# Second block's attention products from operands kept as leading part and rest

## Chip, cores and metric

One core of one Trainium2 chip. The metric is device time in microseconds. The kernel before takes 2527.43 us, the median of 3 runs (2527.28 to 2528.49).

## What is computed

Two transformer blocks, one after the other, over 256 tokens of width 2048, in four-byte floats throughout. The change lies in the attention of the second block alone:

```python
qa, ka = head_rms(q, q_norm_a), head_rms(k, k_norm_a)   # 12 heads of 128, dilated windows, 3 groups of 4
logits = einsum(q, k) * SCALE + bias[bucket(distance)]   # masked
out    = einsum(softmax(logits), v)                      # the three groups are then joined by their log-sum-exp
# 8 further heads (block-sparse attention): the same with q_norm_b, k_norm_b;
# with 256 tokens the only block is the query's own, so it is plain causal attention
```

So there are 20 heads, each with queries, keys and values of 256 tokens by 128. Scores are needed for the first 128 queries against 128 keys and for the second 128 queries against 256 keys: 128 + 256 columns for each head.

## The kernel before, in words

The text calls the engines by the names in the profile. PE multiplies, DVE and ACT read its accumulators and prepare operands, POOL does little, SP issues the loads.

**Large products.** Every weight matrix is split as it arrives. ACT rounds a tile to a shorter form (`whi`, type fp32r, line 1417 in the stage of the change), DVE writes what the rounding left (`wlo`, line 1745), and PE runs three rounded products, leading by leading, leading by rest and rest by leading, into one accumulator. The activations are kept as such a pair too (`hS`, `aS`).

**Attention products of the second block.** These are plain four-byte products. One appears in the records as two weight loads and two MATMULs of the same shape. The attention operands are kept whole: `qk` for queries and keys, `probs` and `probsT` for the probabilities and their transposes, `vN` for the values.

**The stage `in2`.** Its loop over 15 groups makes the queries, keys and values of 20 heads, four 128-wide parts a group. A group has 16 contraction blocks of six 512-column products, and its 8 *points* stand two blocks (12 products) apart. At each point PE, ACT and DVE run the attention steps that are due, in the order of the table `IN2_STEPS` (lines 123 to 146). Then PE goes on with the large products, and at even points ACT and DVE split the next weight unit, four pieces each. The last steps of the table run in the first blocks of the next stage, `mix2`. For head h = 5·it + s the steps are:

- **Q** (ACT 1607, DVE 2096): squares of the group's queries and keys; ACT then copies the values, scaled, into `vN` (1614).
- **R** (DVE 2111): DVE scales the queries and keys in the accumulators of the group into `sq` or `tmp`.
- **B** (PE 1350, ACT 1620, DVE 2117): PE transposes the four halves into `SB[1]` and a score bank. ACT reads the keys with their gain, DVE the queries.
- **S** (PE 1359 and 1360): the scores. DVE adds the bias and takes maxima (1971), ACT does the exponentials (1503).
- **D** (DVE 2147, ACT 1510): reciprocals and scaling of the probabilities.
- **T** (PE 1268): three transposes a head. DVE copies the first two of a group of three, or a single head (2152), and ACT copies the third (1632).
- **O** (PE 1376 and 1377): probabilities by values into `MB`; ACT and DVE then make the pair for `aS` (1636, 2159).

T and O treat three heads together once in each iteration of five heads ("A", s = 0 to 2) and the heads 3 and 4 singly. All of PE's matrix products are recorded under the helper's line 825, and the transposes of the probabilities under 1268.

**Waits.** Each engine runs its list in order. B on PE waits for R's end (`ev_done`), for the previous head's queries and keys, and for all copies of turned probabilities issued so far (`copied2`), since those banks are used again. S waits for the head's queries and keys, and O for `copied2`. PE's large products of a new group wait for the R of two groups before, and those of a new weight unit for its split.

## Time and profile before

| | |
|---|---|
| median of 3 runs | 2527.43 us |
| the profiled execution | 2528.05 us, of which 2525.7 us are the span of its records |
| PE busy | 2509.0 us (99%), 13440 MATMULs |
| PE's weight loads busy | 2154.7 us (85%), they overlap the products |
| DVE busy | 1706.3 us (68%) |
| ACT busy | 1246.0 us (49%) |
| stage `in2` | about 1106 to 1480 us of the span |
| TensorE's granted clock | 1.00 of full speed in `in2` |

How to read it: busy time is the sum of the recorded lengths of an engine's instructions with overlaps counted once. A MATMUL's recorded end is modelled and overlaps the next one, so costs on PE are read here from the distance between starts. A row of a timeline gives the start in us, the length, the engine, the line, the operation, what it writes and reads, the shape and the count. Where a row stands for several instructions, its shape is that of the first.

### The profile page before, as it was taken

To read this page: it belongs to the slowest core of one execution; us is meant where nothing else is said; L and a number is where in the kernel's file an instruction comes from. 1 tells how busy PE (TensorE), PEld (TensorE's weight loads), DVE (VectorE), ACT (ScalarE), POOL (GpSimd) and SP (SyncE) were. 2 spreads that over 40 slices of the span, in tenths; PEclk is the share of its full clock that TensorE was granted. 3 is DMA by queue.
4 is the path that set the end of the run, shared out by engine and by line. 5 is a ranking of instruction groups with operands and counts; after the bars stand their busy time and mean duration, and the time that the engine had idled before them with its cause. 6 is when DMAs were issued, how large, how long until landed. Compare 5 with 4: busy or idle time off the path is not lost.

```text
span 2525.7 us, 39598 instructions
## 1 busy us (share of the span) xinstructions
PE 2509.0 (99%) x13440; PEld 2154.7 (85%) x13440; DVE 1706.3 (68%) x2701; ACT 1246.0 (49%) x2197; POOL 255.7 (10%) x293
## 2 busy tenths in 40 slices
PE   9999999999999999999999999999999999999999
PEld 7888888888888888888888888888888888888888
DVE  7787789966886788685655555447575575665664
ACT  6666555444444444566556554445453443443442
POOL 0000214410330233100000000001100000000000
PEclk9999999999999999999999999999999999999999
DMA  7455445655555565546555455665465555555554
GB/s 244 159 169 160 163 139 188 201 184 195 186 186 194 188 194 187 196 152 200 178 180 181 154 178 188 189 194 192 159 213 191 195 186 199 184 196 190 186 195 133
DMA packets 187120, 463.75 MB, mean 184 GB/s; under 512 B 17610, under 2 KB 45294, under 8 KB 186990
## 3 DMA queue, kind: packets, MB, share of 16 engines
q1 hardware_dynamic: 186318, 459.91, 55.9%
q0 software_dynamic: 672, 2.11, 0.3%
q8 instruction: 80, 1.31, 0.2%
q14 instruction: 50, 0.41, 0.0%
HBM read 459.81 MB, written 2.14 MB: 183 GB/s over the span
## 4 chain that ended last, share of the span: by engine, by line
PE 86%; DVE 7%; issue 3%; ACT 2%; DMA 1%; DVEq 0%; POOL 0%; ACTq 0%; POOLq 0%; SPq 0%
PE G L825 57%; PE SB L825 26%; DVE wlo L1756 3%; PE MB L825 2%; ACT y L1503 1%; ACT whi L1430 1%; DVE y L1971 1%; DMA raw<-in_in 0%; PE SB L1350 0%; DVE og L2054 0%; DVE wlo L1745 0%; PE SB L1268 0%; DMA raw<-in_up 0%; ACT aS L1581 0%; DVE x L559 0%
## 5 line engine op out<-in xcount | busy, mean ns | idle before, releaser
L1756 DVE TENSOR_TENSOR wlo<-raw,whi 128x1024 fp32r<-128x1024 f32 (+1 forms) x542 | 652.9, 1244 | 81.7 <-ACT whi L1430 70.0
L1430 ACT ACTIVATE whi<-raw 128x1024 fp32r<-128x1024 f32 (+1 forms) x542 | 538.3, 1038 | 108.6 <-PE SB L825 42.8
L825 PE MATMUL SB<-whi,hS 128*128 128x512 f32 x1728 | 544.3, 392 | 0.7 <-DVE hS L2172 0.5
L825 PE MATMUL G<-hS,whi 128*128 128x512 f32 (+1 forms) x2240 | 534.5, 391 | 2.6 <-DVE upb L1879 1.6
L825 PEld LDWEIGHTS G<-hS,whi 128*128 128x128 f32 x2240 | 409.6, 188 | 87.0 <-issue 3.4
L825 PE MATMUL G<-aS,whi 128*128 128x512 f32 (+1 forms) x1952 | 466.8, 390 | 0.6 <-DVE og L1879 0.6
L825 PEld LDWEIGHTS G<-aS,whi 128*128 128x128 f32 x1952 | 357.6, 188 | 69.5 <-DVE og L1879 0.8
L1489 ACT ACTIVATE tmp<-G 128x256 f32<-128x256 f32 x278 | 105.9, 381 | 610.6 <-PE G L825 610.4
L825 PEld LDWEIGHTS SB<-whi,hS 128*128 128x128 f32 x1728 | 324.5, 188 | 68.7 <-DVE hS L2172 1.2
L1753 DVE TENSOR_TENSOR wlo<-raw,whi 128x1024 fp32r<-128x1024 f32 (+1 forms) x216 | 246.5, 1182 | 201.0 <-ACT whi L1427 200.4
L825 PE MATMUL SB<-wlo,hS 128*128 128x512 f32 x864 | 336.3, 389 | 0.0
L1427 ACT ACTIVATE whi<-raw 128x1024 fp32r<-128x1024 f32 (+1 forms) x216 | 210.2, 1020 | 254.7 <-PE SB L825 205.3
L825 PEld LDWEIGHTS G<-hS,wlo 128*128 128x128 f32 x2208 | 281.5, 191 | 10.3 <-DVE hS L2172 0.4
L825 PE MATMUL G<-hS,wlo 128*128 128x256 f32 x2208 | 285.1, 283 | 0.0
L825 PEld LDWEIGHTS G<-aS,wlo 128*128 128x128 f32 x1928 | 247.4, 191 | 10.5 <-DVE aS L2058 0.4
L825 PE MATMUL G<-aS,wlo 128*128 128x256 f32 x1928 | 252.2, 283 | 0.4 <-DVE aS L2058 0.2
L825 PE MATMUL G<-whi,hS 128*128 128x512 f32 x704 | 228.2, 395 | 0.0
L1745 DVE TENSOR_TENSOR wlo<-raw,whi 128x512 fp32r<-128x512 f32 x240 | 149.9, 688 | 64.0 <-ACT whi L1417 63.9
L825 PEld LDWEIGHTS SB<-wlo,hS 128*128 128x128 f32 x864 | 162.3, 188 | 33.0
L1417 ACT ACTIVATE whi<-raw 128x512 fp32r<-128x512 f32 x240 | 132.7, 631 | 58.3 <-PE G L825 28.0
L825 PEld LDWEIGHTS G<-whi,hS 128*128 128x128 f32 x704 | 132.2, 188 | 27.0
L825 PE MATMUL G<-wlo,hS 128*128 128x512 f32 x352 | 137.2, 390 | 0.0
(217 smaller groups left out, 1909.7 us busy)
## 6 DMA issues: line engine op xcount, KB each, us to landing
raw<-in_up SPq DMA_DIRECT2D x304, 512.0 KB, 4.5
raw<-in_dn SPq DMA_DIRECT2D x160, 512.0 KB, 4.4
raw<-in_in SPq DMA_DIRECT2D x192, 256.0 KB, 3.5
raw<-in_in SPq DMA_DIRECT2D x64, 512.0 KB, 4.6
raw<-in_out SPq DMA_DIRECT2D x64, 512.0 KB, 4.4
raw<-in_mix SPq DMA_DIRECT2D x64, 512.0 KB, 4.1
raw<-in_dn SPq DMA_DIRECT2D x64, 448.0 KB, 4.0
raw<-in_mix SPq DMA_DIRECT2D x32, 384.0 KB, 3.8
```

What stands on the lines that cost most here:

```text
L825: return pe.matmul(o, w, m, start=start, stop=stop, skip_group_check=half_first)
L1417: act.activation(dst[:, :, part, :], raw8[:, IN2_SLOT(j), :].rearrange("p (k n) -> p k n", k=KPG), ACT.Copy).then_inc(hi_done, 1)
L1427: act.activation(group_weights(whi, slot, half, depth(st, k)), group_raw(h0 % RAW_SLOTS, depth(st, k)), ACT.Copy).then_inc(hi_done, 1)
L1430: act.activation(whi[:, slot, a * P:b * P], raw[:, h0 % RAW_SLOTS, 0:(b - a) * P], ACT.Copy).then_inc(hi_done, 1)
L1489: act.activation(tmp[:, st.bank(p), :], accumulator(st, it, p)[:, T:], ACT.Copy, scale=scale).then_inc(tmp_done, 1)
L1503: end = act.activation(probs[s][:, cols], probs[s][:, cols], ACT.Exp, bias=nm[:, m, n:n + 1], accum_out=den[:, s, n:n + 1])
L1745: dve.tensor_tensor(l_w[:, :, part, :], raw8[:, IN2_SLOT(j), :].rearrange("p (k n) -> p k n", k=KPG), h_w[:, :, part, :].bitcast(F32), ALU ...
L1753: dve.tensor_tensor(group_weights(wlo, slot, half, depth(st, k)), group_raw(h0 % RAW_SLOTS, depth(st, k)), group_weights(whi, slot, half, ...
L1756: dve.tensor_tensor(wlo[:, slot, a * P:b * P], raw[:, h0 % RAW_SLOTS, 0:(b - a) * P], whi[:, slot, a * P:b * P].bitcast(F32), ALU.subtract ...
L1971: end = dve.tensor_tensor_reduce(probs[s][:, o], bank[:, o], m, 1.0, LOWEST, ALU.add, ALU.max, mx[:, s, n:n + 1])
```

## The change

Scores and outputs of the second block are each made of three rounded products in place of one plain product. For this the operands are kept as leading part and rest:

- queries and keys: `parts2` with four 256-column tiles for each of two heads. ACT rounds both (one read more than before), and DVE takes the rest of both by `scalar_tensor_tensor` (before: one `tensor_scalar` for the queries). DVE's two instructions wait for ACT's.
- values: ACT's copy is rounded into `values_hi`, and at the head of step R, DVE writes `values_lo`, two instructions of 128 columns for each value part of the group.
- turned probabilities: ACT rounds all heads, and DVE subtracts for all heads; each subtraction waits for ACT's rounding of the same head.
- the untransposed probabilities take three buffers (`prob5`, head number modulo 3) where they took five.

```diff
@@ PE, step S
-                    pe.wait_ge(hn_done, h + 1)
-                    pe.wait_ge(hn_k, h + 1)
-                    mm(bank[:, 0:P], qk[s][:, 0:P], qk[s][:, T:T + P], True, True)
-                    mm(bank[:, P:P + T], qk[s][:, P:T], qk[s][:, T:2 * T], True, True).then_inc(scores2, 1)
+                    pe.wait_ge(hn_done, 2 * h + 2)
+                    q_h, q_l, k_h, k_l = qk(h)
+                    for o, qs, n in ((bank[:, 0:P], slice(0, P), P), (bank[:, P:P + T], slice(P, T), T)):
+                        mm(o, q_h[:, qs], k_h[:, 0:n], True, False)
+                        mm(o, q_h[:, qs], k_l[:, 0:n], False, False)
+                        end = mm(o, q_l[:, qs], k_h[:, 0:n], False, True)
+                    end.then_inc(scores2, 1)
@@ PE, step O
                     pe.wait_ge(copied2, q + 1)
-                    pe.wait_ge(copied2_third, it + 1)
                     for s in ss:
-                        mm(MB[:, 0:T], vN[:, s, 0, :], probsT[s][:, 0:T], s == ss[0], False)
-                        end = mm(MB[:, P:T], vN[:, s, 1, :], probsT[s][:, T:T + P], False, s == ss[-1])
+                        t_h, t_l = turned_hi[s], turned_lo[s]
+                        mm(MB[:, 0:T], v_hi(s, 0), t_h[:, 0:T], s == ss[0], False)
+                        mm(MB[:, 0:T], v_hi(s, 0), t_l[:, 0:T], False, False)
+                        mm(MB[:, 0:T], v_lo(s, 0), t_h[:, 0:T], False, False)
+                        mm(MB[:, P:T], v_hi(s, 1), t_h[:, T:T + P], False, False)
+                        mm(MB[:, P:T], v_hi(s, 1), t_l[:, T:T + P], False, False)
+                        end = mm(MB[:, P:T], v_lo(s, 1), t_h[:, T:T + P], False, s == ss[-1])
@@ ACT, step B
-                    act.activation(qk[s][:, T:], in2_scores(5 * it + s)[:, 0:T], ACT.Copy, ...).then_inc(hn_k, 1)
+                    act.activation(q_h, SB[1][:, 0:T], ACT.Copy, scale=...).then_inc(hn_q, 1)
+                    act.activation(k_h, in2_scores(h)[:, 0:T], ACT.Copy, scale=...).then_inc(hn_k, 1)
@@ ACT, step T
-                elif name == "TA":
-                    act.wait_ge(turned2, 3 * it + 1)
-                    act.activation(probsT[2], turn_bank(it, 2)[:, 0:384], ACT.Copy).then_inc(copied2_third, 1)
+                elif name in ("TA", "T3", "T4"):
+                    b, ss = GROUP[name[1]]
+                    act.wait_ge(turned2, 3 * it + b + 1)
+                    for s in ss:
+                        act.activation(turned_hi[s], turn_bank(it, s)[:, 0:384], ACT.Copy).then_inc(turned_hi_done, 1)
@@ DVE, step R
                     dve.wait_ge(tmp_done, ST["in2"].t(0, it) + 1)
+                    for c, h, part in in2_parts(it):
+                        if part < 2:
+                            continue
+                        for half in range(2):
+                            dve.scalar_tensor_tensor(v_lo(h % HEADS_IT, half), in2_acc(it, half)[:, c * P:(c + 1) * P],
+                                                     rs[:, half:half + 1], v_hi(h % HEADS_IT, half).bitcast(F32),
+                                                     ALU.mult, ALU.subtract)
@@ DVE, step B
-                    dve.tensor_scalar(qk[s][:, 0:T], SB[1][:, 0:T], ..., ALU.mult).then_inc(hn_done, 1)
+                    dve.wait_ge(hn_q, h + 1)
+                    dve.scalar_tensor_tensor(q_l, SB[1][:, 0:T], ..., q_h.bitcast(F32), ALU.mult, ALU.subtract).then_inc(hn_done, 1)
+                    dve.wait_ge(hn_k, h + 1)
+                    dve.scalar_tensor_tensor(k_l, in2_scores(h)[:, 0:T], ..., k_h.bitcast(F32), ALU.mult, ALU.subtract).then_inc(hn_done, 1)
@@ DVE, step T
-                    dve.wait_ge(turned2, 3 * it + b + 1)
-                    for s in ss[:2]:
-                        end = dve.tensor_copy(probsT[s], turn_bank(it, s)[:, 0:384])
+                    for s in ss:
+                        dve.wait_ge(turned_hi_done, 5 * it + s + 1)
+                        end = dve.tensor_tensor(turned_lo[s], turn_bank(it, s)[:, 0:384], turned_hi[s].bitcast(F32), ALU.subtract)
                     end.then_inc(copied2, 1)
```

Loads, large products, the table of steps and the first block are as before.

## Rows read from the trace of the kernel before

**Rows 1.** The page: engines' busy time (share, instructions); one costly group (busy, mean ns)

```profile
PE 2509.0 (99%) x13440; PEld 2154.7 (85%) x13440; DVE 1706.3 (68%) x2701; ACT 1246.0 (49%) x2197; POOL 255.7 (10%) x293
...
L825 PE MATMUL G<-hS,wlo 128*128 128x256 f32 x2208 | 285.1, 283 | 0.0
```

**Rows 2.** Busy time, 1300 to 1400 us: PE, PEld, DVE, ACT, POOL; clock, DMA

```profile
1300.00:1400.00 100.00, 100.00 (x472) 83.51 (x472) 57.80 (x143) 59.08 (x165) 4.97 (x4) 1.00 0.56 180
```

**Rows 3.** PE around one head's scores: start, length, operation, count

```profile
1151.63 0.39 PE L825 MATMUL G<-wlo,hS 128*128 128x512 f32 x1
...
1152.10 0.82 PE L825 MATMUL SB<-heads 128*128 128x128 f32 x4
...
1152.98 0.40 PE L825 MATMUL SB<-wlo,hS 128*128 128x512 f32 x1
```

**Rows 4.** PE around the outputs of one group of three heads

```profile
1191.46 2.13 PE L825 MATMUL MB<-y,vN 128*128 128x256 f32 x12
1193.43 0.60 PE L1350 MATMUL SB<-cs,tmp 128*128 128x128 f32 x4
```

**Rows 5.** PE in the first block: rounded products of 512 and of 256 columns

```profile
897.68 4.47 PE L825 MATMUL G<-hS,whi 128*128 128x512 f32 x19
901.99 1.72 PE L825 MATMUL G<-hS,wlo 128*128 128x256 f32 x13
```

**Rows 6.** PE weight loads around four products of one column each

```profile
1134.02 0.64 PEld L825 LDWEIGHTS SB<-cs,y 128*128 128x128 f32 x4
1134.58 0.19 PEld L825 LDWEIGHTS G<-whi,hS 128*128 128x128 f32 x1
```

**Rows 7.** PE weight loads after four transposes; the last two are rounded

```profile
1161.26 0.19 PEld L825 LDWEIGHTS SB<-whi,hS 128*128 128x128 f32 x1
1161.37 0.19 PEld L825 LDWEIGHTS SB<-wlo,hS 128*128 128x128 f32 x1
```

**Rows 8.** Groups by shape, 1134 to 1520 us: count, busy, mean ns, idle before

```profile
L2117 DVE TENSOR_SCALAR heads<-SB,gqs 128x256 f32<-128x256 f32 x20 | 9.7, 484 | 10.3 <-PE SB L1350 10.3
L1620 ACT ACTIVATE heads<-SB,pv 128x256 f32<-128x256 f32 x20 | 9.4, 472 | 17.5 <-PE SB L1350 17.1
L2152 DVE COPY y<-SB 128x384 f32<-128x384 f32 x16 | 8.5, 554 | 1.7 <-PE SB L1268 1.7
...
L1971 DVE CUSTOM_DVE_ANT_0 y<-SB,bias 128x256 f32<-128x256 f32 x20 | 8.4, 421 | 0.0
...
L1971 DVE CUSTOM_DVE_ANT_0 y<-SB,bias 128x128 f32<-128x128 f32 x20 | 5.7, 286 | 6.6 <-issue 6.6
...
L1632 ACT ACTIVATE y<-SB 128x384 f32<-128x384 f32 x4 | 2.0, 498 | 0.3 <-PE SB L1268 0.3
```

**Rows 9.** DVE timeline, the last rests of the normed input

```profile
1120.30 1.68 DVE L2172 SCALAR_TENSOR_TENSOR hS<-x,pv,hS 128x256 fp32r<-128x256 f32 x4
```

**Rows 10.** DVE timeline before and after the first head's transposes

```profile
1148.06 0.72 DVE L2111 TENSOR_SCALAR tmp<-SB,rs 128x128 f32<-128x128 f32 x2
...
1151.10 0.48 DVE L2117 TENSOR_SCALAR heads<-SB,gqs 128x256 f32<-128x256 f32 x1
```

**Rows 11.** PE timeline at the first head's transposes

```profile
1148.84 0.66 PE L1350 MATMUL SB<-cs,sq 128*128 128x128 f32 x4
```

**Rows 12.** DVE timeline at the first group's turned probabilities

```profile
1189.83 1.02 DVE L2152 COPY y<-SB 128x384 f32<-128x384 f32 x2
```

**Rows 13.** DVE timeline ahead of head 16 (heads 12 and 17 likewise)

```profile
1433.44 0.73 DVE L2111 TENSOR_SCALAR tmp<-SB,rs 128x128 f32<-128x128 f32 x2
```

**Rows 14.** PE timeline at head 16's transposes

```profile
1434.45 0.60 PE L1350 MATMUL SB<-cs,sq 128*128 128x128 f32 x4
```

**Rows 15.** PE timeline at head 4's transposes

```profile
1211.59 0.63 PE L1350 MATMUL SB<-cs,sq 128*128 128x128 f32 x4 [0.18 <-issue]
```

**Rows 16.** PE timeline at head 15: two turns, outputs, transposes

```profile
1410.82 0.63 PE L1350 MATMUL SB<-cs,tmp 128*128 128x128 f32 x4 [1.11 <-DVE y L2152]
```

**Rows 17.** DVE timeline at head 15

```profile
1410.01 0.56 DVE L2152 COPY y<-SB 128x384 f32<-128x384 f32 x1
```

More of the change, by code:

```diff
@@ L288, in build @@
         x = sb("x", [P, KT, T])
+        at_y = -(-nc.sbuf_base // 32) * 32
         y = sb("y", [P, KT, T])
+        turned5 = nc.alloc_sbuf_tensor_at("turned5", [P, 6, 384], F32R, offset=at_y + 4 * 3 * 384)
         hS = sb("hS", [P, KT, 2 * T], F32R)
@@ L401, in build, with qk @@
         bias_swa = [hb(7), hb(8)]
-        qk = [hb(2 * s, 2 * T) for s in range(5)]
+        def qk(h):
+            return [parts2[:, 4 * (h % 2) + i, :] for i in range(4)]
         ub = [heads[:, i * 258:(i + 1) * 258] for i in range(4)]
@@ L408, in build, with v_hi, v_lo @@
         probsT = [yflat[:, (5 + s) * 384:(6 + s) * 384] for s in range(5)]
+        prob5 = [yflat[:, s % 3 * 384:(s % 3 + 1) * 384] for s in range(5)]
+        turned_hi, turned_lo = ([turned5[:, 2 * (s % 3) + i, :] for s in range(5)] for i in range(2))
+        def v_hi(s, half):
+            return values_hi[:, s, half, :]
+        def v_lo(s, half):
+            return values_lo[:, s, half, :] if s < 4 else values_lo4[:, half, :]
         ident = cs[:, CS["ident"]:CS["ident"] + P]
@@ L462, in build @@
         scores2 = sem("att2_scores")
-        copied2_third = sem("att2_third_copied")
-        hn_sq, hn_mm, hn_ms, hn_pow, hn_done, hn_k = (
-            sem(f"head_norm_{n}") for n in ("sq", "turned", "ms", "pow", "done", "keys"))
+        turned_hi_done = sem("att2_leading_copied")
+        hn_sq, hn_mm, hn_ms, hn_pow, hn_done, hn_q, hn_k = (
+            sem(f"head_norm_{n}") for n in ("sq", "turned", "ms", "pow", "done", "queries", "keys"))
         y_step, sqy, sqa, yg = sem("y_step"), sem("y_squared"), sem("squares_added"), sem("y_gained")
@@ L1364, in step @@
                     for s in ss:
-                        end = turn(turn_bank(it, s), probs[s])
+                        end = turn(turn_bank(it, s), prob5[s])
                     end.then_inc(turned2, 1)
@@ L1613, in step @@
                         for half in range(2):
-                            end = act.activation(vN[:, h % HEADS_IT, half, :], in2_acc(it, half)[:, c * P:(c + 1) * P], ACT.Copy,
+                            end = act.activation(v_hi(h % HEADS_IT, half), in2_acc(it, half)[:, c * P:(c + 1) * P], ACT.Copy,
                                                  scale=rs[:, half:half + 1])
@@ L1618, in step @@
                     s = int(name[1])
-                    act.wait_ge(hn_mm, 5 * it + s + 1)
-                    act.activation(qk[s][:, T:], in2_scores(5 * it + s)[:, 0:T], ACT.Copy, scale=par("ka" if s < 3 else "kb")).then_inc(hn_k, 1)
+                    h = 5 * it + s
+                    act.wait_ge(hn_mm, h + 1)
+                    q_h, _, k_h, _ = qk(h)
+                    act.activation(q_h, SB[1][:, 0:T], ACT.Copy, scale=gqs[:, 0:1] if s < 3 else gqs[:, 1:2]).then_inc(hn_q, 1)
+                    act.activation(k_h, in2_scores(h)[:, 0:T], ACT.Copy, scale=par("ka" if s < 3 else "kb")).then_inc(hn_k, 1)
                 elif name in ("S2", "S3", "S4"):
@@ L2115, in step @@
                     s = int(name[1])
-                    dve.wait_ge(hn_mm, 5 * it + s + 1)
-                    dve.tensor_scalar(qk[s][:, 0:T], SB[1][:, 0:T], gqs[:, 0:1] if s < 3 else gqs[:, 1:2], None,
-                                      ALU.mult).then_inc(hn_done, 1)
+                    h = 5 * it + s
+                    q_h, q_l, k_h, k_l = qk(h)
+                    dve.wait_ge(hn_q, h + 1)
+                    dve.scalar_tensor_tensor(q_l, SB[1][:, 0:T], gqs[:, 0:1] if s < 3 else gqs[:, 1:2], q_h.bitcast(F32),
+                                             ALU.mult, ALU.subtract).then_inc(hn_done, 1)
+                    dve.wait_ge(hn_k, h + 1)
+                    dve.scalar_tensor_tensor(k_l, in2_scores(h)[:, 0:T], par("ka" if s < 3 else "kb"), k_h.bitcast(F32),
+                                             ALU.mult, ALU.subtract).then_inc(hn_done, 1)
                 elif name[0] == "S":
```

28 lines of the change are left out of this document (17 added, 11 removed).

## Prediction

> **What bounds the kernel now.** I read the page first: PE is busy for 2509.0 us, 99% of the span [rows 1]. Whatever lengthens PE's own list, or makes it wait, goes straight into the time; what DVE and ACT gain or lose counts only where PE waits for them. The table by windows says the same of the stage of the change, and how much room the other engines have: from 1300 to 1400 us PE is busy throughout at the full clock, DVE for 57.8 us and ACT for 59.1 [rows 2]. Then the PE timeline, where the reader should look at distances between starts: around one head's scores [rows 3], around the outputs of three heads [rows 4], and in the plain streams of rounded products [rows 5]. Last come the timelines of DVE and PE at the places where PE is nearly late already [rows 10 to 17]. Only one step there makes PE wait for long now, 1.11 us at the transposes of head 15 [rows 16].
>
> A change of up to 0.2% of the time, 5.1 us, is about what a measurement of this kernel can't tell from none.
>
> **PE's own work, before.** Two large products before and after the scores of a head start 1.35 us apart [rows 3]; three large products lie in that distance, at 0.227 us each (19 starts in 4.31 us [rows 5]), so the scores cost 1.35 − 0.68 = 0.67 us. The outputs of three heads take 1193.43 − 1191.46 = 1.97 us, 0.66 a head [rows 4]. The plain products that go cost 20 × (0.67 + 0.66) = 26.6 us.
>
> **PE's own work, after.** Each head has three rounded products of 128 and three of 256 columns for the scores, and the same for the outputs. The trace has the second kind: 13 of 256 columns in 1.72 us, the last recorded at 0.283, so (1.72 − 0.28) / 12 = 0.120 us each [rows 1, 5]. It doesn't have the first, so I bound it. *From below:* 0.227 for 512 columns and 0.120 for 256 make 0.42 ns a column and 0.013 us fixed, which would give 128 columns 0.067 us. *From above:* a plain product costs what is left of the scores, 0.67 for 384 columns, so 0.223 for 128; a rounded product no faster than that is the far end. *Between:* products of one column can't be held up by columns, yet their loads come 0.11 us apart: four of them and the large product they follow fill 1134.58 − 1134.02 = 0.56 us, less 0.227 leaves 0.33 for three [rows 6]. A weight load of 128 columns thus sets a floor of 0.11 us under each product. The floor holds for rounded weights as well: after a row of transposes one rounded load follows the other by 1161.37 − 1161.26 = 0.11 us [rows 7]. Every product here loads its own weights, even where two neighbours use the same. So I take 0.11 us for 128 columns. Scores and outputs then cost 3 × 0.11 + 3 × 0.12 = 0.69 us a head and step, 27.6 us in all: **1.0 us more** than now. Three products in place of four passes sound like a saving of a quarter; half of them are too short to collect it.
>
> The Trainium skill speaks against this floor and for the change: "TensorE: Matmul & The Clock Gate", section "Back-to-back issue gap", gives 81 ns a product in a sustained stream of loads and products of 128 columns. By that, PE's part would be 120 × 0.029 = 3.5 us less than I say. No row shows so short a distance between loads of 128 columns; those here are at 0.11 [rows 6, 7].
>
> **ACT.** It gains one read of 256 columns a head (0.472 us each [rows 8]) and 16 readings of 384 columns (0.498 us each [rows 8]), 17.4 us over some 385 us. It idles 41% of them [rows 2]. Nothing is queued critically behind it: by the steps' table the scores come at least 2.7 us (12 products) after the transposes, and the new chain of two ACT reads and a DVE rest takes about 0.47 + 0.47 + 0.49 = 1.4 us.
>
> **DVE.** Instructions follow each other faster than their recorded lengths. Four rests of 256 columns with a gain take 1.68 us, (1.68 − 0.48) / 3 = 0.40 each [rows 9]. Two of these replace one `tensor_scalar` of 0.484 [rows 8], recorded, some 0.40 in pace: +0.40 a head, hidden where DVE idles. The values' rests are new, 40 of 128 columns. By the pair 421 and 286 ns for 256 and 128 columns [rows 8], half the columns save 0.135, so 0.27 us each; 0.2 and 0.32 are the bounds. The 16 copies of 384 columns (0.554 [rows 8], pace 0.46 since two take 1.02 [rows 12]) become 20 subtractions of the same size. In all about 8 + 11 + 2 = 21 us in 385, which DVE's idle 42% holds on average [rows 2]. It doesn't hold it everywhere, since the values' rests stand at the head of step R, and PE's transposes B wait for R's end. There are two such rests (0.53 us) in most groups, four (1.06) in some. Place by place, with 0.1 us of tolerance since a load may come that much late:
>
> - *Head 0.* R ends at 1148.06 + 0.72 = 1148.78 and the transposes start at 1148.84 [rows 10, 11]: no margin. **+0.5.** Its query rest also ended only at 1151.58 [rows 10], with the scores at 1152.10 [rows 3]; two rests in its place and the shift by 0.53 use that up, **+0.1.**
> - *Heads 12, 16 and 17.* R ends at 1434.17 and the transposes' products start at 1434.45, their load 0.23 earlier [rows 13, 14]; the two others look alike. 0.53 less a margin of 0.15 is 0.4 each: **+1.1.**
> - *Outputs of heads 0 to 2.* The copies end at 1189.83 + 1.02 = 1190.85, and the outputs start at 1191.46, their load 0.23 earlier [rows 4, 12]. Ahead of them come four values' rests (1.06) and a third subtraction (0.46), less a margin of 0.5: **+1.0.**
> - *Head 4.* The transposes already wait for the copy of head 3, 0.18 us of it recorded as idle [rows 15]. Two rests: **+0.5.**
> - *Head 15.* PE waits 1.11 us for the copy of head 14 [rows 16, 17]. Four rests stand ahead of it, 1.06, and ACT's rounding comes first: **+1.2.** Behind this wait stand only large products.
>
> Elsewhere the margins are over 0.7 us for two rests, or DVE idles in between. The waits come to **4.4 us**. PE's queue holds all large products behind them; these go late as one and nothing makes it up, as PE is the bound. If DVE didn't lag, the 4.4 would be nothing. SP and POOL have no new instruction; POOL's power steps come before R and stay. The three-buffer rotation of the probabilities adds no wait that the transposes of later heads did not already have.
>
> **Sum.** 1.0 + 4.4 = 5.4 us on the profiled execution's 2528.05, so 2533.5; the median before is 0.6 lower, so **2532.9 us**, +0.2%, right at the edge of what can be told. My own error in the waits is about 1.5 us either way, and it is skewed upwards, since each of the 64 steps on PE is a place where I may have missed one.
>
> **Rivals.**
>
> *A. Short rounded products are limited by their columns, not by loads: not slower.* Loads would overlap; 0.067 in place of 0.11 takes off 120 × 0.043 = 5.2 us, a little of it lost to longer waits: about 2528.0, no change. For: the loads are recorded under the products. Against: the distance of 0.11 [rows 6, 7]. It decides from a distance of about 0.10 us downwards, where the sum falls clearly under 0.2%. By the 81 ns of the Trainium skill (same page and section) the time would be 2529.4; the trace, with 0.11, doesn't bear that out so far.
>
> *B. Short rounded products run at the plain rate,* 0.223 us. 120 × 0.113 = 13.6 us more, with 1 us of the waits hidden under it: 2545.5. For: the kernel before uses no rounded product under 256 columns, so no row excludes it. Against: the plain one is two records, of two passes each; a single record has nothing to repeat.
>
> *C. DVE absorbs the rests.* If R's new instructions are as short as 0.2 us or the margins larger than the starts show, only PE's part and a third of the waits remain: 2530, no change. Against: the margin of zero at head 0.
>
> *D. DVE falls behind for good,* at each S and T: 0.2 us at 40 places, 2541. Against: 42% idle.
>
> **How the numbers follow.** My forecast has 0.52, A 0.17, B 0.16, C 0.10, D 0.05. The forecast lies between 2531.5 and 2535, and about 0.62 of it above 2532.5 (0.2%). Slower: 0.32 + 0.16 + 0.05 = 0.53. Faster needs A with no new waits, 2522.4 and below: 0.03. Within 0.2%: 0.44. B alone holds 0.16 and the tails as much again, so the range has to reach it: 2528 to 2546.
>
> **What would show it.** Right: starts of rounded products 0.11 apart at 128 columns and 0.12 at 256, and waits of PE's transposes (line of B) for DVE at heads 0, 4, 12, 15, 16 and 17 with some 4 to 6 us in total, one of 1 us at the first outputs. The granted clock stays at full, since no wait is long. Wrong: distances of 0.07 or 0.22 for the short products, or waits under 2 us, or over 10.

## The result

The changed kernel takes **2533.79 us** (median of 15 executions, 2531.72 to 2534.48); the kernel before, measured beside it, 2526.9 us (15, 2526.02 to 2528.49). The ratio is 1.0026, 95% interval 1.0019 to 1.0033: slower by 6.9 us. The lower end of the interval lies just under the 0.2% that the prediction took as the least that can be told, so slower is shown, and slower by more than 0.2% only nearly. The forecast was 2532.9 in a range of 2528 to 2546, with most of the chance on slower.

The profiled execution took 2534.48 us, its span is 2532.7. The page of the profile after, busy time by engine:

```profile
PE 2512.7 (99%) x13520; PEld 2158.7 (85%) x13520; DVE 1725.0 (68%) x2765; ACT 1259.2 (50%) x2233; POOL 256.3 (10%) x293
```

PE has 80 instructions more and is busy 3.7 us longer; the span grew by 7.0. So at least 3.3 us of the loss aren't work of PE but waiting, and part of the 3.7 is work at a lower clock, as shown below. DVE's 19 us and ACT's 13 us more would cost nothing by themselves.

The waits of PE in the stage of the change (1134 to 1534 us), first in the kernel before, then after. Columns: who waits for whom, us in total, times, the longest:

```profile
PE SB L1350 <- DVE y L2152: 1.1, 1, 1.1
PE SB L1350 <- issue: 0.2, 1, 0.2
```

```profile
PE SB L1371 <- DVE turned L2197: 2.9, 2, 2.4
PE MB L848 <- DVE turned L2197: 1.1, 1, 1.1
PE SB L1371 <- DVE tmp L2150: 0.4, 1, 0.4
```

L1371 is the transposes B (heads 4 and 15 in the first line, head 0 in the last), L848 with MB the outputs of the first three heads. 1.3 us of recorded waits became 4.4, at the places named. A wait shorter than the record of the matmul before it isn't listed, which is why heads 12, 16 and 17 are missing; distances between starts show them.

Now the PE timeline. The scores of head 1 after the change, with a `wlo` product on either side, as in [rows 3]:

```profile
1166.49 0.39 PE L848 MATMUL SB<-wlo,hS 128*128 128x512 f32 x1
1166.72 0.40 PE L848 MATMUL SB<-whi,hS 128*128 128x512 f32 x1
1166.95 0.85 PE L848 MATMUL SB<-parts 128*128 128x128 f32 x6
1167.64 0.39 PE L848 MATMUL SB<-whi,hS 128*128 128x512 f32 x1
1167.87 0.40 PE L848 MATMUL SB<-wlo,hS 128*128 128x512 f32 x1
```

From 1166.49 to 1167.87 are 1.38 us with three large products in them, at 0.227 each: 0.70 for the scores, where the kernel before has 0.67 [rows 3]. From the first of the six to the large product behind them are 0.69 us, which is 3 × 0.11 + 3 × 0.12, as forecast. That holds for the row as a whole and not for each start. One by one, the starts after the first come 0.06, 0.11, 0.11, 0.17 and 0.12 us after the one before. It is the weight loads that are evenly spaced. At head 0, six of them and the first behind them (PEld is the engine of weight loads):

```profile
1152.01 0.75 PEld L848 LDWEIGHTS SB<-parts 128*128 128x128 f32 x6 [0.20 <-DVE parts L2161]
1152.69 0.19 PEld L848 LDWEIGHTS SB<-whi,hS 128*128 128x128 f32 x1
```

1152.69 − 1152.01 = 0.68 us for six, 0.11 each, 0.12 for the wide ones. The outputs of the first group, in PE's timeline again:

```profile
1191.38 0.39 PE L848 MATMUL G<-whi,hS 128*128 128x512 f32 x1
1192.89 0.50 PE L848 MATMUL MB<-turned,values_hi 128*128 128x256 f32 x2 [1.11 <-DVE turned L2197]
...
1195.00 0.62 PE L1371 MATMUL SB<-cs,tmp 128*128 128x128 f32 x4
```

They take 1195.00 − 1192.89 = 2.11 us, where they took 1.97 [rows 4], and PE waited 1.11 us for them. Of the 0.14 us, 0.08 is what the three groups of three grow that don't wait; the rest belongs to the wait. Their operands, in DVE's timeline:

```profile
1186.63 1.12 DVE L2138 SCALAR_TENSOR_TENSOR values_lo<-SB,rs,values_hi 128x128 fp32r<-128x128 f32 x4
1187.67 1.36 DVE L2150 TENSOR_SCALAR tmp<-SB,rs 128x128 f32<-128x128 f32 x4
1188.94 2.50 DVE L1777 TENSOR_TENSOR wlo<-raw,whi 128x512 fp32r<-128x512 f32 x4
1191.35 1.48 DVE L2197 TENSOR_TENSOR turned<-SB,turned 128x384 fp32r<-128x384 f32 x3
```

The four rests of the values push everything behind them by 1.04 us (1187.67 − 1186.63), and a third subtraction follows the two, so the last ends at 1192.83, where the copies ended at 1190.85 [rows 12].

At head 0 the first two rests stand in the same way ahead of R, and PE's transposes now show a wait, where [rows 11] have none:

```profile
1146.25 0.60 DVE L2138 SCALAR_TENSOR_TENSOR values_lo<-SB,rs,values_hi 128x128 fp32r<-128x128 f32 x2
1146.77 1.35 DVE L2150 TENSOR_SCALAR sq<-SB,rs 128x128 f32<-128x128 f32 x4
1148.05 0.72 DVE L2150 TENSOR_SCALAR tmp<-SB,rs 128x128 f32<-128x128 f32 x2
```

```profile
1148.82 0.66 PE L1371 MATMUL SB<-cs,sq 128*128 128x128 f32 x4 [0.36 <-DVE tmp L2150]
```

Head 15 is the largest place. DVE's and PE's timelines, to be held against [rows 16, 17]:

```profile
1409.86 1.11 DVE L2138 SCALAR_TENSOR_TENSOR values_lo<-G,rs,values_hi 128x128 fp32r<-128x128 f32 x4
1410.89 1.35 DVE L2150 TENSOR_SCALAR tmp<-G,rs 128x128 f32<-128x128 f32 x4
1412.17 2.48 DVE L1777 TENSOR_TENSOR wlo<-raw,whi 128x512 fp32r<-128x512 f32 x4
1414.58 0.55 DVE L2197 TENSOR_TENSOR turned<-SB,turned 128x384 fp32r<-128x384 f32 x1
```

```profile
1415.27 1.09 PE L1371 MATMUL SB<-cs,tmp 128*128 128x128 f32 x4 [2.36 <-DVE turned L2197]
1416.01 0.78 PE L848 MATMUL SB<-whi,hS 128*128 128x512 f32 x1
1416.58 0.63 PE L848 MATMUL SB<-wlo,hS 128*128 128x512 f32 x1
1417.01 1.05 PE L848 MATMUL SB<-whi,hS 128*128 128x512 f32 x2
```

PE waits 2.36 us in place of 1.11. And something is here that the prediction didn't have: the four transposes last 1.09 us instead of 0.63, and the large products start 0.43 us apart (1416.58 to 1417.01) instead of 0.23. The table by windows gives the reason. Its columns are the window, its length, then busy time of PE, PEld, DVE, ACT and POOL with instructions, the granted clock, the share of DMA, GB/s:

```profile
1414.00:1418.00 4.00, 2.73 (x9) 2.38 (x10) 2.33 (x6) 0.84 (x2) 0.00 (x0) 0.63 0.77 252
1418.00:1422.00 4.00, 4.00 (x18) 3.29 (x17) 0.91 (x2) 1.58 (x3) 0.00 (x0) 0.94 0.01 4
```

The granted clock is below full in both windows; from 1410 to 1414 it is 1.00. At half (1.2 in place of 2.4 GHz), the missing 0.37 × 4 and 0.06 × 4 us stand for some 3.4 us. It fell near the end of PE's wait at head 15: from 1412.90 to 1415.27, the wait, the mean is 0.96, and from 1415.27 to 1418.50 it is 0.50. Before the wait PE was busy throughout.

**Where the growth is.** For every step of the stage I took the distance between the `wlo` product before it and the one after it, less 0.2275 us for each large product between. The 53 steps so seen sum to 43.85 us before and to 50.38 after. The growth, step by step:

| step | growth, us | forecast |
|---|---|---|
| B of head 0; its scores | 0.51; 0.08 | 0.5; 0.1 |
| outputs of heads 0 to 2 | 1.44, of it 0.08 PE's own | 1.0 |
| B of head 4 | 0.39 | 0.5 |
| B of heads 12, 16, 17 | 0.35, 0.35, 0.36 | 0.4 each |
| head 15, turns, outputs and B | 1.85, of it 0.59 from the half clock | 1.2 |
| each of the other scores; other outputs | 0.03; 0.02 to 0.04 a head | 0.02; 0.03 |
| large products behind head 15, at half clock | 0.9, outside the 6.53 of the steps | 0 |

The two shares of the half clock are differences from a second trace of the same kernel without it (the first experiment). From the first large product of the stage to the last product of this kind, near the end of the program, the changed kernel takes 7.56 us more, of which the steps and the half clock give 7.4. The span is only 7.0 longer because this execution reached the stage 0.55 us sooner (first large product at 1105.50, against 1106.05), and that varies from execution to execution.

### The profile page after: what moved, and what is told of

Same layout as the page of the kernel before. It is cut to its first block, busy times and chain, and to the rows that moved or that the text cites. A ratio compares the mean times of both kernels' runs of the same rounds, so it can differ in the third digit from the quotient of the medians.

```text
span 2532.7 us, 39820 instructions
## 1 busy us (share of the span) xinstructions
PE 2512.7 (99%) x13520; PEld 2158.7 (85%) x13520; DVE 1725.0 (68%) x2765; ACT 1259.2 (50%) x2233; POOL 256.3 (10%) x293
## 3 DMA queue, kind: packets, MB, share of 16 engines
q0 software_dynamic: 672, 2.11, 0.3%
## 4 chain that ended last, share of the span: by engine, by line
PE 83%; DVE 9%; ACT 3%; issue 3%; DMA 1%; DVEq 0%; POOL 0%; ACTq 0%; POOLq 0%; SPq 0%
PE G L848 56%; PE SB L848 25%; DVE wlo L1788 3%; PE MB L848 2%; ACT y L1531 1%; DVE wlo L1777 1%; ACT whi L1458 1%; DVE y L2003 1%; DMA raw<-in_in 0%; PE SB L1371 0%; DVE og L2086 0%; DMA raw<-in_up 0%; ACT aS L1609 0%; DVE sq L2150 0%; DVE tmp L2150 0%
## 5 line engine op out<-in xcount | busy, mean ns | idle before, releaser
L848 PE MATMUL SB<-whi,hS 128*128 128x512 f32 x1728 | 543.1, 391 | 0.7 <-DVE hS L2217 0.5
L848 PE MATMUL G<-hS,whi 128*128 128x512 f32 (+1 forms) x2240 | 534.2, 391 | 2.6 <-DVE upb L1911 1.6
L848 PEld LDWEIGHTS G<-hS,whi 128*128 128x128 f32 x2240 | 409.5, 188 | 86.7 <-issue 3.4
L848 PE MATMUL G<-aS,whi 128*128 128x512 f32 (+1 forms) x1952 | 466.7, 390 | 0.6 <-DVE og L1911 0.6
L848 PEld LDWEIGHTS G<-aS,whi 128*128 128x128 f32 x1952 | 357.6, 188 | 69.3 <-DVE og L1911 0.8
L848 PEld LDWEIGHTS SB<-whi,hS 128*128 128x128 f32 x1728 | 325.0, 188 | 68.8 <-DVE hS L2217 1.2
L848 PE MATMUL SB<-wlo,hS 128*128 128x512 f32 x864 | 336.9, 390 | 0.0
L848 PEld LDWEIGHTS G<-hS,wlo 128*128 128x128 f32 x2208 | 281.5, 191 | 10.4 <-DVE hS L2217 0.4
L848 PE MATMUL G<-hS,wlo 128*128 128x256 f32 x2208 | 285.1, 283 | 0.0
L848 PEld LDWEIGHTS G<-aS,wlo 128*128 128x128 f32 x1928 | 247.4, 191 | 10.5 <-DVE aS L2090 0.4
L848 PE MATMUL G<-aS,wlo 128*128 128x256 f32 x1928 | 252.2, 283 | 0.4 <-DVE aS L2090 0.2
L848 PE MATMUL G<-whi,hS 128*128 128x512 f32 x704 | 226.3, 393 | 0.0
L848 PEld LDWEIGHTS SB<-wlo,hS 128*128 128x128 f32 x864 | 162.6, 188 | 32.9
L848 PEld LDWEIGHTS G<-whi,hS 128*128 128x128 f32 x704 | 132.2, 188 | 26.7
L848 PE MATMUL G<-wlo,hS 128*128 128x512 f32 x352 | 137.2, 390 | 0.0
```

The costliest lines, as they stand in the source:

```text
L848: return pe.matmul(o, w, m, start=start, stop=stop, skip_group_check=half_first)
```

## The experiments

Sums of steps are those of the method above, from the profiled execution of each kernel. Medians are compared with those of the kernel before, measured beside them on the same chip: 2526.3 us for the first four rows, 2526.29 for the next four, 2526.25 for the last three, 27 executions each. The two differ by up to 0.9 us, since a time also holds what varies outside the stage.

| kernel | median, us | ratio [95%] | sum of steps |
|---|---|---|---|
| changed kernel again | 2532.74 | 1.0027 [1.0016, 1.0039] | 49.88 |
| rests behind R | 2532.78 | 1.0023 [1.0013, 1.0033] | 49.07 |
| head 15 later | 2530.01 | 1.0016 [1.0007, 1.0025] | 47.20 |
| products alone | 2528.27 | 1.0007 [0.9998, 1.0016] | 45.11 |
| operands alone | 2531.85 | 1.002 [1.0011, 1.0029] | 48.69 |
| new table, rests behind R | 2526.39 | 0.9999 [0.999, 1.0008] | 43.45 |
| before, new table | 2524.54 | 0.9994 [0.9985, 1.0003] | 42.19 |
| short products of 64 columns | 2532.54 (one) | none | 49.73 |
| mixed | 2521.54 | 0.9981 [0.9972, 0.999] | 39.21 |
| mixed outputs alone | 2523.01 | 0.9987 [0.9978, 0.9996] | 40.75 |
| before, new table, again | 2524.62 | 0.9993 [0.9984, 1.0002] | not taken |

### The changed kernel again

No edit: the kernel after once more, to see what in its trace recurs.

> The changed kernel once more, profiled anew. Its first trace has a stretch of 3.4 us at half the granted clock, which starts inside the wait of 2.5 us before head 15's transposes and costs some 1.3 us. Theory W (the wait brings the half clock): it stands at the same place again, or, where this execution escapes it, the span is shorter by about 1.3 us and nothing else moves. Rival (the half clock is chance): it turns up elsewhere or nowhere. The three waits of over 1 us (first outputs, head 15) and head 0's stand in either case: 7 us over the kernel before with the half clock, 5.7 to 6 without.

The median is 2532.74 us. The waits recur to 0.1 us. The half clock doesn't, in the execution that was profiled. The windows from 1410 and from 1414 us:

```profile
1410.00:1414.00 4.00, 1.62 (x14) 1.38 (x13) 4.00 (x9) 1.08 (x3) 0.00 (x0) 1.00 0.67 202
1414.00:1418.00 4.00, 4.00 (x21) 3.33 (x20) 0.88 (x3) 1.36 (x3) 0.00 (x0) 1.00 0.48 150
```

PE is busy for 1.62 of the first 4 us, so here too it waits 2.4 us, and yet the clock stays at 1.00. Step by step the two traces of the same program differ at head 15 alone: 0.59 us less in the step and 0.9 in the large products behind it, 1.5 us. Where the half clock stands is known from traces alone, and two have it: the first, and that of the next experiment, at the same place, with 0.63 from 1414 to 1418 us.

Each execution's own mean clock says how often it happens, since 3.4 us at half clock make 0.999 of 2532. Of the changed kernel's 15 executions, ten have 0.999 and take 2533.3 to 2534.5 us (median 2534.1); five have 1.000 and take 2531.7 to 2532.9 (median 2532.4). The two sets don't overlap. Of the seven here, two have 0.999 (2533.96 and 2534.55), five 1.000 (median 2532.65). The kernel before has 1.000 in all of the 81 executions measured beside the experiments. So the same program has two times 1.7 us apart. The figure has three decimals, so a stretch at half clock of under some 2.5 us (2532 × 0.0005 × 2) would not show in it.

### The values' rests behind R

```diff
@@ DVE, step R
-                    for c, h, part in in2_parts(it):
-                        if part < 2:
-                            continue
-                        for half in range(2):
-                            dve.scalar_tensor_tensor(v_lo(h % HEADS_IT, half), in2_acc(it, half)[:, c * P:(c + 1) * P],
...
                     end.then_inc(ev_done, 1)
+                    for c, h, part in in2_parts(it):
+                        if part < 2:
+                            continue
+                        for half in range(2):
+                            end = dve.scalar_tensor_tensor(v_lo(h % HEADS_IT, half), in2_acc(it, half)[:, c * P:(c + 1) * P],
...
+                    end.then_inc(rests_done, 1)
@@ PE, before the group that overwrites the accumulators
                             pe.wait_ge(ev_done, g - 1 if h else g)
+                            if h >= 2:
+                                pe.wait_ge(rests_done, h - 1)
```

> The values' rests move on DVE from the head of step R to its end and get a semaphore of their own, so that the transposes of a head no longer wait for them; PE's next use of the accumulators does. Theory W: the extra waits of heads 0, 12, 16 and 17 (0.5 and three times 0.35 us) go, 1.5 us, while those at the first outputs, head 4 and head 15 stay, since their copies are queued behind the rests all the same; about 5.5 us over the kernel before. Rival (PE's own longer list is the cost): no change, 7 us over.

The four B of heads 0, 12, 16 and 17 go back to their old length: 0.49 us less at head 0, 0.35 at each of the others. This shows that the rests ahead of R are what PE waited for there. But of head 0's 0.49 nothing is gained: its scores now wait.

```profile
PE SB L849 <- DVE parts L2166: 0.3, 1, 0.3
```

The lines of heads 4 and 15 and of the first outputs stand as they were: the rests still lie ahead of the turned probabilities in DVE's list. In all the steps lose 1.3 us, 0.2 of it at head 15, where the half clock of this execution began a little later; 1.5 were expected, with head 0's. The median doesn't show it, as five of nine executions had the half clock; those with 1.000 alone have a median of 2531.2, against 2532.65 of the changed kernel measured beside it.

### Head 15's transposes two points later

```diff
             begun = max(begun, turned + 2)
+        if h == 15:
+            begun = max(begun, turned + 2)
         scored = begun + (2 if begun % POINTS == 3 else 1)
```

> In the table of steps, head 15's transposes come two points after the transposes of head 14's probabilities, where they stood at the same point. Nothing else is changed. Theory W: the wait of 2.5 us goes and the half clock with it: 2.5 + 1.3 = 3.8 us less than the changed kernel, some 3.2 us over the kernel before. Rival (the half clock is chance): 2.5 us less and the half clock still in some of the profiles. Rival (the wait is only moved): no gain.

The wait of 2.4 us is gone, with the 1.1 us of it that was there before the change:

```profile
PE MB L850 <- DVE turned L2199: 1.1, 1, 1.1
PE SB L1373 <- DVE turned L2199: 0.6, 1, 0.6
PE SB L1373 <- DVE tmp L2152: 0.4, 1, 0.4
```

The half clock is gone too: none of the 11 executions has 0.999. The median is 2530.01, 2.7 us less than that of the changed kernel beside it; the steps are 49.88 − 47.20 = 2.7 us less than in its second trace. Both differences are against executions at full clock, so they are the price of the wait alone; the 3.8 us expected counted the half clock as well. A cut of one wait took the half clock with it, so the clock goes with that wait; that it doesn't go with the rounded products, the next pair of runs shows.

### The products alone, and the operands alone

The first is the kernel before, with each plain product replaced by three equal rounded ones. The rests are left out: all three are products of the leading parts. The outputs are treated like the scores shown. DVE and ACT have the work of before.

```diff
-                    mm(bank[:, 0:P], qk[s][:, 0:P], qk[s][:, T:T + P], True, True)
-                    mm(bank[:, P:P + T], qk[s][:, P:T], qk[s][:, T:2 * T], True, True).then_inc(scores2, 1)
+                    for i in range(3):
+                        mm(bank[:, 0:P], qk[s][:, 0:P], qk[s][:, T:T + P], i == 0, i == 2)
+                    for i in range(3):
+                        end = mm(bank[:, P:P + T], qk[s][:, P:T], qk[s][:, T:2 * T], i == 0, i == 2)
+                    end.then_inc(scores2, 1)
```

> The kernel before, with three rounded products in place of each plain one, all three made with the leading parts (the rests are left out and not computed), so PE's list is that of the changed kernel while DVE's and ACT's are those of before. Theory: short rounded products stand 0.11 us apart, so PE's part is 40 x 0.03 = 1.2 us over the kernel before, with one wait of 1.1 us at head 15 as before. Rival (PE's list is most of the cost): 4 us or more over.

The second is the changed kernel with all its rounding and subtracting, and plain products of the leading parts; the products with the rests are left out, in the outputs as in the scores.

```diff
-                        mm(o, q_h[:, qs], k_h[:, 0:n], True, False)
-                        mm(o, q_h[:, qs], k_l[:, 0:n], False, False)
-                        end = mm(o, q_l[:, qs], k_h[:, 0:n], False, True)
+                        end = mm(o, q_h[:, qs].bitcast(F32), k_h[:, 0:n].bitcast(F32), True, True)
```

> The changed kernel with one plain product in place of each three rounded ones, made from the leading parts alone (the rests are computed as in the changed kernel, but no product reads them). ACT's and DVE's lists are the changed kernel's, PE's that of before. Theory W: all waits stay, so 4.9 us over the kernel before, and 1.3 more in executions with the half clock. Together with the run of PE's list alone (2 us over by the medians, 1.3 by the steps) that makes the whole. Rival (the waits come from PE's longer list as well): under 3 us.

Their waits of PE, the products alone first:

```profile
PE SB L1357 <- DVE yR L2164: 1.1, 1, 1.1
```

```profile
PE SB L1371 <- DVE turned L2191: 3.0, 2, 2.4
PE MB L848 <- DVE turned L2191: 1.2, 1, 1.2
PE SB L1371 <- DVE tmp L2144: 0.4, 1, 0.4
```

The products alone leave the waits of before (the one of 0.2 us too) and lengthen each scores step by 0.03 us and the outputs by 0.02 to 0.04 a head: 1.26 us in all. Their median is 2.0 us over the kernel before, with an interval that takes in no change, so the size rests on the steps. The operands alone have the waits of the changed kernel, to 0.1 us, and cost 4.84 (by the median of their executions at full clock, 2530.22, it is 3.9). The sum, 6.10, stands beside 49.88 − 43.85 = 6.03 us in the second trace of the changed kernel, which has no half clock, and 6.53 − 0.59 = 5.94 in the first. The two parts add up to within 0.2 us, without helping or hurting one another. Six of the 11 executions with the operands alone have the half clock, none of those with the products alone: again it goes with the wait.

### A table without the waits

In the table of steps, the transposes B may not begin at the point of a turn or the one after it (the two after it for the first turn), head 0's scores come a point later, and so do the first outputs.

```diff
     scored = turned = 0
+    turns = []
...
         if s == 3:
             begun = max(begun, turned + 2)
-        scored = begun + (2 if begun % POINTS == 3 else 1)
+        while any(0 <= begun - t < (3 if t == turns[0] else 2) for t in turns):
+            begun += 1
+        scored = begun + (2 if begun % POINTS == 3 or h == 0 else 1)
...
             turned = scored + 4
+            turns.append(turned)
-            out += [(scored + (1 if scored % POINTS == 7 else 2), -1, f"D{of}", it), (turned, 0, f"T{of}", it), (turned + 2, 3, f"O{of}", it)]
+            out += [(scored + (1 if scored % POINTS == 7 else 2), -1, f"D{of}", it), (turned, 0, f"T{of}", it), (turned + (3 if len(turns) == 1 else 2), 3, f"O{of}", it)]
```

With the rests behind R, on the changed kernel:

> The changed kernel with all its waits removed by order alone: the values' rests late as in the second run, and a table in which no head's transposes follow a turn of probabilities by less than two points, the first outputs stand three points after their turn, and the scores of head 0 two after its transposes. Theory W: no wait of PE in the stage but under 0.2 us, no half clock, so the kernel before plus PE's 1.3 us, less the 1.1 and 0.35 us that the kernel before waits itself: 0 over it, 2526 to 2527. Rival (DVE is short of time in general): waits turn up at the new places, 3 us or more over.

And on the kernel before, as it stands:

> The kernel before with that table. It loses its own wait of 1.1 us at head 15 and 0.35 at head 4: 1.5 us under the kernel before, 0.06%, within what a comparison can tell only by the trace. Rival (its short wait is made up elsewhere): no change in the steps' sum.

Neither has a recorded wait of PE in the stage. The window from 1134 to 1534 us of the changed kernel with the new table:

```profile
1134.00:1534.00 400.00, 400.00 (x1950) 335.88 (x1950) 249.49 (x584) 244.49 (x635) 19.32 (x16) 1.00 0.56 179
```

It took 2526.39 us, the time of the kernel before: all the waits were a matter of the order, in the table and in step R. But the table isn't the change's own gain: the kernel before gets 1.7 us out of it too, 2524.54. Between these two, both free of waits, the steps differ by 43.45 − 42.19 = 1.26 us, the same number as with the products alone; their medians differ by 1.85. So with the best order for both the change still loses.

### Short products of 64 columns

The short rounded products of the changed kernel read 64 columns in place of 128; their other 64 columns are left out.

```diff
-                    for o, qs, n in ((bank[:, 0:P], slice(0, P), P), (bank[:, P:P + T], slice(P, T), T)):
+                    for o, qs, n in ((bank[:, 0:64], slice(0, P), 64), (bank[:, P:P + T], slice(P, T), T)):
```

> The changed kernel with its short rounded products cut from 128 to 64 columns (the second half of the keys of the first 128 queries, and 64 of the second 128 queries' outputs over the second half of the values, are left out). If a weight load is the floor, the products still start 0.11 us apart and the steps' sum stays the same to 0.1 us. If columns set the distance, it shrinks by 0.027 us for each of 120 products, 3.2 us.

One execution: 2532.54 us, with the clock at 1.000. Around head 0's scores:

```profile
1151.08 0.88 PE L848 MATMUL SB<-parts 128*128 128x64 f32 x6
1151.80 0.39 PE L848 MATMUL SB<-whi,hS 128*128 128x512 f32 x1
```

The six take 1151.80 − 1151.08 = 0.72 us, and 0.74 at head 0 of the changed kernel, whose operands come late there. In the other heads' scores the step is 0.705 us, against 0.701 with 128 columns; fewer columns at 0.42 ns would have taken 0.08 off. The whole sum of steps, 49.73, is 0.15 us under that of the second trace of the changed kernel, where 3.2 would have gone if columns set the distance. The loads stand as before:

```profile
1151.01 0.75 PEld L848 LDWEIGHTS SB<-parts 128*128 128x128 f32 x6 [0.19 <-DVE parts L2161]
1151.69 0.19 PEld L848 LDWEIGHTS SB<-whi,hS 128*128 128x128 f32 x1
```

Six loads take 1151.69 − 1151.01 = 0.68 us again. What half the columns change is single starts: the second product of a row now comes as little as 0.03 us after the first, and the row's end doesn't move, since the load behind isn't there sooner. So products can start closer than 0.11 us, and the loads, 0.11 us apart, set the pace of the row. Whether that is the length of a load of 128 columns or a fixed distance between any two loads is open: no run here makes a load shorter or leaves one out.

### Mixed products

If a product costs the larger of its columns and its load, in the mean of a row, wide and short blocks want different forms. A plain product is two records; for 128 columns they cost 0.22 us in all, and three rounded ones 0.33. For 256 columns it is 0.44 against 0.36. So this version keeps the three rounded products for the 256-column blocks and goes back to one plain product for the 128-column blocks, on top of the new table and the rests behind R. DVE copies the 128 columns of queries, keys and turned probabilities that have to be kept whole; ACT keeps the values of the second 128 tokens whole, and their rests go.

```diff
@@ PE, step S
+                    mm(bank[:, 0:P], *whole(h), True, True)
-                    for o, qs, n in ((bank[:, 0:P], slice(0, P), P), (bank[:, P:P + T], slice(P, T), T)):
+                    for o, qs, n in ((bank[:, P:P + T], slice(P, T), T),):
@@ PE, step O
-                        mm(MB[:, P:T], v_hi(s, 1), t_h[:, T:T + P], False, False)
-                        mm(MB[:, P:T], v_hi(s, 1), t_l[:, T:T + P], False, False)
-                        end = mm(MB[:, P:T], v_lo(s, 1), t_h[:, T:T + P], False, s == ss[-1])
+                        end = mm(MB[:, P:T], vN[:, s, 1, :], turned_whole[s], False, s == ss[-1])
@@ DVE, step T
-                        end = dve.tensor_tensor(turned_lo[s], turn_bank(it, s)[:, 0:384], turned_hi[s].bitcast(F32), ALU.subtract)
+                        dve.tensor_tensor(turned_lo[s][:, 0:T], turn_bank(it, s)[:, 0:T], turned_hi[s][:, 0:T].bitcast(F32), ALU.subtract)
+                        end = dve.tensor_copy(turned_whole[s], turn_bank(it, s)[:, T:384])
```

> The version without waits (table and late rests), with three rounded products for the 256-column blocks alone, and one plain product for the 128-column blocks, whose operands are kept whole (a second copy of their 128 columns on VectorE). Nothing is left out. By theory M (a product costs the larger of its columns and its weight load, the wide plain one costs 0.44 us, three wide rounded 0.36, the short plain one 0.22, three short rounded 0.33): each head's scores take 0.58 us and its outputs 0.58, where the version without waits has 0.70 and 0.70 and the kernel before 0.67 and 0.67; 20 heads give 4.8 us less than the version without waits, so 2521.5 us or so (2520.5 to 2523), 3 us under the kernel before with the new table. Rival: the change of kind (plain after rounded) costs the PE something of its own, or VectorE's further copies give back a wait at the scores: then the scores' and outputs' steps show over 0.62 us or a wait of VectorE's parts, and the time stays at 2524 or above.

The same for the outputs alone, with the scores as in the kernel before:

> As the mixed version, for the outputs alone; the scores are the plain products of the kernel before. Nothing is left out. Theory M: 0.58 us for a head's outputs and 0.67 for its scores, so 1.8 us less than the kernel before with the new table, 2522.7 us or so (2521.5 to 2524). Rival (as before): over 0.62 us in the outputs' steps, or a wait on VectorE, and 2524 us or more.

And beside them, for comparison on the same chip:

> The kernel before with the new table once more, on the same chip as the two mixed versions, so that they are compared within one call: 2524.5 us (2523.8 to 2525.4 in the run before), ratio 0.9993 to the kernel before.

The mixed version takes **2521.54 us** (2520.33 to 2522.1, 11 executions), ratio 0.9981 with an interval of 0.9972 to 0.999: 4.7 us faster than the kernel before, 11 to 12 faster than the changed kernel. PE's timeline around head 0's scores:

```profile
1152.15 0.39 PE L858 MATMUL SB<-heads 128*128 128x128 f32 x2
1152.29 0.60 PE L858 MATMUL SB<-parts 128*128 128x256 f32 x3
1152.73 0.39 PE L858 MATMUL SB<-whi,hS 128*128 128x512 f32 x1
```

1152.73 − 1152.15 = 0.58 us, where plain products take 0.67 and six rounded ones 0.69 to 0.70. It has no recorded wait of PE in the stage, and its steps sum to 39.21, 2.98 under the kernel before with the new table; the medians differ by 3.1. The outputs alone give 1.44 of that (1.6 by the medians). The medians, 2521.54 and 2523.01, are the 2521.5 and 2522.7 expected to 0.3 us. The steps give somewhat less than expected: 4.24 in place of 4.8 us under the version without waits, and 1.44 in place of 1.8 for the outputs alone. The rival, a cost of going from plain to rounded products, doesn't show.

## Why the prediction was right, and where it wasn't

**The total.** 2532.9 was forecast against a median before of 2527.4, so +5.5. Measured were +6.9. In the executions without the half clock it is 2532.4 against 2526.9: +5.5. That this is the forecast to the tenth is luck: measured a second time it is 2532.65 against 2526.3, +6.35, and the steps at full clock say 6.0, where the prediction's sum was 5.4. Both terms of the sum came out somewhat larger, as below. The mechanism was the right one: PE is the bound, the three short products don't pay, and the values' rests in front of step R make PE late.

**PE's own work.** Forecast 1.0 us, measured 1.26, twice (products alone; the two kernels without waits). The price of 0.11 us for a short rounded product, taken from one-column loads [rows 6] and a pair of rounded loads [rows 7], held for the mean of a row; the difference is 0.01 us a step. The sign given for it, starts 0.11 apart, did not come in that form: the second short product of a row mostly starts 0.06 us after the first, which by the prediction's own words ("distances of 0.07") would have spoken for rival A. The row's sum and the distances of the loads decide. Rival A (limited by columns) fell with the 64-column run. The 81 ns of the Trainium skill ("TensorE: Matmul & The Clock Gate", section "Back-to-back issue gap") don't show here: in these rows loads stand 0.11 us apart, and the row of six takes 0.69 us. Rival B, the plain rate, was wrong by the same rows.

**The waits.** Forecast 4.4, measured 4.84 with the operands alone. The places were all found and no other carried over 0.1 us. Head 15 without the half clock is 1.26, against 1.2. What was mis-sized is one term, the outputs of heads 0 to 2: 1.0 forecast, 1.36 found. The prediction counted four rests and a third subtraction, 1.52 us, and a margin of 0.5. Measured, DVE's last operand ends 1192.83 − 1190.85 = 1.98 us later, while PE arrives only 0.15 later. The rest is on ACT, of which the prediction said that nothing is queued critically behind it. Its squares of this group, from which DVE's list follows, start at 1181.16, and at 1180.68 before: 0.48 us later, and only 0.15 of that is PE's delay. The 0.48, the four rests (1.04) and the third subtraction (0.46) are the 1.98. The lateness begins at head 2's transposes, ten us earlier. ACT's timeline in the kernel before, then in the changed one:

```profile
1170.89 0.47 ACT L1620 ACTIVATE heads<-SB,pv 128x256 f32<-128x256 f32 x1 [4.14 <-PE SB L1350]
1171.27 2.19 ACT L1417 ACTIVATE whi<-raw 128x512 fp32r<-128x512 f32 x4
```

```profile
1171.02 0.47 ACT L1650 ACTIVATE parts<-SB,gqs 128x256 fp32r<-128x256 f32 x1 [4.17 <-PE SB L1371]
1171.39 0.47 ACT L1651 ACTIVATE parts<-SB,pv 128x256 fp32r<-128x256 f32 x1
1171.74 0.63 ACT L1445 ACTIVATE whi<-raw 128x512 fp32r<-128x512 f32 x1
```

From the first read to the roundings of the weights are 0.38 us before and 0.72 after. It is the added read of the queries: behind it stand four roundings, the exponentials and the scaling of three heads, and then the squares. The trace shows this chain; no run takes the read away by itself. Rival C (DVE absorbs the rests) and D (DVE falls behind for good) fell: PE waits for them at seven places and for head 0's scores, and is on time at all others.

**The step that failed** is "the granted clock stays at full, since no wait is long". The wait at head 15 grew from 1.1 to 2.4 us, and the clock fell to half in ten of 15 executions, for some 3.4 us, which cost 1.5 us in the profiled one (0.59 in the step, 0.9 in the large products behind it). It wasn't in the sum, and it wasn't in the range's working either. Since more than half of the 15 executions have it, the median is one of them, and it is what lies between 5.5 and 6.9.

**What stays open.** Why the same wait of 2.4 us takes the clock down in one execution and not in the next. In no kernel without it does the mean clock show a fall: none of 77 executions (head 15 later, products alone, the new table on either kernel, both mixed versions), and none of the 81 of the kernel before, whose wait at this place is 1.1 us. The longest waits of PE in its profile, the one at the very start apart, are 1.6 us; none between 1.6 and 2.4 us was tried.

## What to carry to other kernels

Price a rounded product by the larger of its columns and its weight load: here 0.11 us is the least for any in the mean of a row, three short ones cost more than the plain product that they replace and three wide ones less, so choose by block. Where one engine is the bound and a table orders the work, new instructions on an engine with idle time cost up to their length wherever the consumer was just in time; list those places by the ends of one timeline and the starts of the other, and move the steps in the table in the same edit. A wait of the bound engine that grows, here from 1.1 to 2.4 us, may cost more than itself, through the clock.

## What the hardware showed that was not expected

The granted clock fell to half at a single wait of 2.4 us in an engine otherwise busy at 99%, in 23 of the 43 executions of the kernels that have that wait (the changed one in both runs, rests behind R, operands alone, 64 columns), and in none without it. A row of rounded products takes no less time when its short ones read 64 columns in place of 128: the loads stand 0.11 us apart in both (six in 0.68 us), though single products start 0.06 us apart, and 0.03 with 64 columns. Plain and rounded products can follow each other at no cost that shows: the mixed five records of a head's scores take 0.58 us, which is 0.22 + 0.36, and those of a single head's outputs, which go into one accumulator, 0.60.
